# Prompt pooling of a hybrid decoder layer: from banded matmuls to channel-major sums on GpSimd

## What was changed

p of the prompt is now made by channel (`PT`, weights stationary, 512 tokens a chain) and kept in fp32 in `pch`, with the last 16 columns of the block before in front. GpSimd adds shifted columns: 2, then 4, 8 and 16 for the channel groups that need them, and subtracts `win` times p, which VectorE makes (`PW`). The factor 1/win goes into the pooling weights; the first 16 tokens get a correction factor. The banded products stay for the sample tile alone (`WIN4`). In the lists of the engines, `Q` is split by half and stands between the score groups `S`, with `PT` behind them; some other entries move too. The state output of the prompt is written transposed.

```diff
-            def P(t, parts=(0, 1)):
...
-                ins = chain(b[:, 0:256], lambda k: hT[:, k, t * 128:(t + 1) * 128], lambda k: w[:, k, 0:256], 8, 4 * parts[0], 4 * parts[-1] + 4)
+            def PT(j, ft, parts=(0, 1)):
...
+                ins = chain(b[:, :], lambda k: w[:, k, ft * 128:(ft + 1) * 128], lambda k: hT[:, k, c0:c1], 8, 4 * parts[0], 4 * parts[-1] + 4)
...
# tensor_program, blocks 0 and 1
-            for t in range(4):
-                P(t, (0,))
-            Q(0, (0,))
-            for t in range(4):
-                P(t, (1,))
-            Q(0, (1,))
-            WIN(0)
+            for part in range(2):
+                PT(0, 0, (part,))
+                PT(0, 1, (part,))
+                Q(0, 0, (part,))
+                Q(0, 1, (part,))
...
             V(4)
             T(5)
-            P(4)
+            spatial_bias()
             V(5)
             T(6)
-            P(5)
+            MIX(0, 0)
+            MIX(0, 1)
             T(7)
             V(6)
-            spatial_bias()
-            MIX(0, 0)
-            MIX(0, 1)
-            P(6)
             MIX(0, 2)
+            MIX(0, 3)
             V(7)
...
# tensor_program, block 2
+            U(2, 0)
             KV()
-            V(11)
+            U(2, 1)
             T(12)
             S(0, 0)
-            WIN(2)
-            U(2, 0)
+            Q(2, 0)
             S(0, 1)
-            U(2, 1)
+            Q(2, 1)
             AV(0, 0)
+            PT(2, 0)
             MIX(2, 0)
             AV(0, 1)
+            PT(2, 1)
...
# scalar_program
-                up(fn(pr[:, 0:256], place[("p", t)][:, 0:256], AF.Identity), "phi", t)
+                    up(fn(pch[:, ft, 0:16], pch[:, ft, 512:528], AF.Identity), "pch", j, ft, "old")
...
+                up(fn(pch[:, ft, 16:528], place[("p", j, ft)][:, :], AF.Identity), "pch", j, ft)
...
# vector_program
-                up(tt(pr[:, 256:512], b[:, 0:256], pr[:, 0:256], ALU.subtract), "plo", t)
...
-                    up(copy(pm[:, ft, c0:c1], place[("win", j, ft)][:, 0:c1 - c0]), "pm", j, ft)
+                up(ts(pw_of[j][ft], pch[:, ft, 16:528], wcol[:, ft:ft + 1], None, ALU.mult), "pw", j, ft)
...
# gpsimd_program
+            def SUMS(j, ft, steps=(2, 4, 8, 16)):
+                a, b, p, pw = sumA, sumB_of[j], pch[:, ft, :], pw_of[j][ft]
...
+                    up(tt(a[:, 0:526], p[:, 2:528], p[:, 1:527], ALU.add), "sums", j, ft, 2)
...
+                    up(tt(b[:, 0:524], a[:, 2:526], a[:, 0:524], ALU.add), "sums", j, ft, 4)
...
+                    up(tt(a[:, 0:520], b[:, 4:524], b[:, 0:520], ALU.add), "sums", j, ft, 8)
...
+                    up(tt(b[64:128, 0:512], a[64:128, o:o + 512], a[64:128, o - n:o - n + 512], ALU.add), "sums", j, ft, 16)
...
+                    tt(pm[0:64, ft, c0:c1], a[0:64, o:o + 512], pw[0:64, :], ALU.subtract)
+                    up(tt(pm[64:128, ft, c0:c1], b[64:128, 0:512], pw[64:128, :], ALU.subtract), "pm_p", j, ft)
...
             rstd(4)
+            SUMS(0, 0)
             rstd(5)
+            SUMS(0, 1, (2,))
             rstd(6)
+            mask(0)
+            SUMS(0, 1, (4,))
             rstd(7)
-            mask(0)
-            load("kv")
+            SUMS(0, 1, (8, 16))
             MIX(0, 0)
...
# sync_program
-            dma(sp.dma_start(out=bnd[:, B_CUR:B_SC], in_=cb[:, B_CUR:B_SC]), "d_bnd")
```

More of the change, by code:

```diff
@@ L16 @@
 SPLITS = [(0, 436), (436, 872), (872, 1308), (1308, 1744), (1744, 2176)]
-C_MASK, C_GV, C_PS, C_END = 0, 128, 132, 134
-B_ID, B_CUR, B_PREV, B_FST, B_SC, B_SS, B_END = 0, 128, 640, 704, 832, 1344, 2368
+C_MASK, C_GV, C_PS, C_IW, C_LW, C_FC, C_END = 0, 128, 132, 134, 136, 138, 170
+B_ID, B_SC, B_SS, B_END = 0, 128, 640, 1664
 class Marks:
@@ L107, in write_program @@
         prs = xlo16[:, 7680:8192]
-        prt = [CRf[:, i * 512:512 + i * 512] for i in range(5)]
+        pch = CRf[:, 0:2112].bitcast(F32).rearrange("p (f c) -> p f c", f=2)
         bnds = CRf[:, 2560:4096]
@@ L129, in write_program @@
         pscol = cstt[:, C_PS:C_PS + 2]
+        iwcol = cstt[:, C_IW:C_IW + 2]
+        wcol = cstt[:, C_LW:C_LW + 2]
+        first = cstt[:, C_FC:C_FC + 32].rearrange("p (f c) -> p f c", f=2)
         bnd = sb("bnd", [128, B_SC + 64], BF16)
         ones = bnd[:, B_SC:B_SC + 64]
+        sumA = sb("sumA", [128, 528], F32)
+        sumB_of = [pm[:, 0, 1024:2080].bitcast(F32)] * 2 + [Xlo[:, 1024:1552]] * 2
+        pw_of = [(CRf[:, 2112:3136].bitcast(F32), pm[:, 1, 1024:2048].bitcast(F32))] * 2 + [(Xlo[:, 1552:2064], Xlo[:, 2064:2576])] * 2
+        srow = xst[2][:, 640:896]
         identb = bnd[:, B_ID:B_ID + 128]
@@ L352, in bc @@
[L352 to L387, removed]
@@ new lines, in PT @@
+                if 0 in parts:
+                    take(("p", j, ft), ("pch", j, ft))
+                    if j == 0 and ft == 0:
+                        pe.wait_ge(*at(*w_mark("pq", 0)))
+                if 1 in parts and j == 0 and ft == 0:
+                    pe.wait_ge(*at(*w_mark("pq", 1)))
+                b = place[("p", j, ft)]
+                ins = chain(b[:, :], lambda k: w[:, k, ft * 128:(ft + 1) * 128], lambda k: hT[:, k, c0:c1], 8, 4 * parts[0], 4 * parts[-1] + 4)
+                if 1 in parts:
+                    up(ins, "mm_pt", j, ft)
@@ new lines, in P4, with Q @@
+            def P4():
+                w = W("pq")
+                b = take(("p4",), ("p4", "rows"))
+                up(chain(b[:, 0:256], lambda k: hT[:, k, 2048:2176], lambda k: w[:, k, 0:256], 8, 0, 8), "mm_p4")
+            def Q(j, ft, parts=(0, 1)):
+                w = W("pq")
+                c0, c1 = hcols(j)
+                if j >= 3 and ft == 0:
+                    for t in btiles(j):
+                        pe.wait_ge(*at(HT_BY[t], t))
+                if 0 in parts:
+                    take(("q", j, ft), ("q", j, ft))
+                b = place[("q", j, ft)]
+                ins = chain(b[:, 0:c1 - c0], lambda k: w[:, k, 256 + ft * 128:256 + (ft + 1) * 128], lambda k: hT[:, k, c0:c1],
+                            8, 4 * parts[0], 4 * parts[-1] + 4)
+                if 1 in parts:
+                    up(ins, "mm_q", j, ft)
@@ new lines, in WIN4 @@
+            def WIN4():
+                pe.wait_ge(*at("p4", "lo"))
+                pe.wait_ge(*at("sth", "lo"))
+                pe.wait_ge(*at("d_bnds"))
+                for ft in range(2):
+                    b = take(("win", ft), ("pm", 4, ft))
+                    terms = [(prs[:, hl * 256:hl * 256 + 256], bnds[:, 0:512]) for hl in range(2)] + \
+                            [(sth[0:120, c, hl, :], bnds[0:120, 512 + c * 512:1024 + c * 512]) for c in range(2) for hl in range(2)]
+                    for ti, (lh, tab) in enumerate(terms):
+                        for hh in range(2):
+                            g = 2 * ft + hh
+                            ins = mm(b[hh * 64:(hh + 1) * 64, 0:128], lh[:, g * 64:(g + 1) * 64], tab[:, g * 128:(g + 1) * 128], ti == 0, ti == len(terms) - 1)
+                    up(ins, "mm_win", ft)
@@ L634, in tensor_program @@
             U(1, 1)
+            T(9)
             MIX(1, 0)
-            T(9)
             U(1, 2)
@@ L641, in tensor_program @@
             MIX(1, 2)
+            PT(1, 0)
             MIX(1, 3)
-            P(8)
             T(11)
[L646 to L649, removed]
+            PT(1, 1)
+            V(8)
+            V(9)
             TM(0)
-            V(8)
+            V(10)
             TM(1)
-            V(9)
-            V(10)
+            V(11)
+            U(2, 0)
             KV()
-            V(11)
+            U(2, 1)
             T(12)
             S(0, 0)
-            WIN(2)
-            U(2, 0)
+            Q(2, 0)
             S(0, 1)
-            U(2, 1)
+            Q(2, 1)
             AV(0, 0)
+            PT(2, 0)
             MIX(2, 0)
             AV(0, 1)
+            PT(2, 1)
+            MIX(2, 1)
             U(2, 2)
-            MIX(2, 1)
+            MIX(2, 2)
             U(2, 3)
-            MIX(2, 2)
             MIX(2, 3)
-            P(12)
             S(1, 0)
-            P(13)
-            P(14)
+            Q(3, 0)
             S(1, 1)
-            P(15)
-            Q(3)
+            Q(3, 1)
             AV(1, 0)
+            PT(3, 0)
             AV(1, 1)
+            PT(3, 1)
             V(12)
@@ L685, in tensor_program @@
             V(15)
-            Q(4)
-            P(16)
+            Q(4, 0)
+            Q(4, 1)
+            P4()
             V(16)
-            WIN(3)
-            WIN(4)
+            WIN4()
             U4()
@@ L810, in V, with PT, P4 @@
                 up(fn(gv_of[t][:], place[("v", t)][:, :], AF.Gelu_apprx_tanh), "gv", t)
[L812 to L816, removed]
-                up(fn(pr[:, 0:256], place[("p", t)][:, 0:256], AF.Identity), "phi", t)
+            def PT(j, ft):
+                act.wait_ge(*at("mm_pt", j, ft))
+                if j:
+                    act.wait_ge(*at("pm_p", j - 1, ft))
```

(240 more changed lines are left out.)

67 lines of the change are left out of this document (18 added, 49 removed).

## The computation

```python
h = rmsnorm(x, g_mix)
u, v, p, q, gate_logits = jnp.split(h @ w_in, cuts, axis=-1)   # widths 512, 512, 256, 256, 3072
a = chunk_spatial_gate(gelu(u), layernorm(gelu(v), g_v, b_v), w_s, b_s) @ w_out_a
# multiscale_pool, per channel group of 64 with window win = 2, 4, 8, 16:
#   mean over the trailing win tokens (fewer at the prompt's start) minus the token itself,
#   then a 64 x 64 linear map per group and a scale
pooled, pool_tail = multiscale_pool(pool_prev, p, start_pos, w_pool, pool_scale)
b = pooled @ w_out_b
c = memory_attend(q, mem_k, mem_v) @ w_out_c                    # 4 heads, 256 memory tokens
x = x + (sig(g_a) * a + sig(g_b) * b + sig(g_c) * c) @ w_o
x = x + square(relu(rmsnorm(x, g_ffn) @ w_up)) @ w_down
# returned besides y: pool_tail, the last 15 rows of p, and other states
```

## The kernel as it stood

| | before |
|---|---|
| median of 3 runs | 925.58 us |
| profiled execution, its own time / its span | 925.71 us / 923.9 us |
| TensorE (PE) busy | 905.3 us, 98% |
| VectorE (DVE) busy | 386.6 us, 42% |
| ScalarE (ACT) busy | 309.0 us, 33% |
| GpSimd (POOL) busy | 262.9 us, 28% |
| chain that ended last | PE 94%, ACT 2%, DMA 1%, issue 1%, DVE 1% |

### Its profile

How to read it: one execution, slowest core, us unless ns; L and a number is a source line. 1 busy time by engine, 2 the same in 40 slices (tenths; PEclk the granted TensorE clock), 3 DMA queues, 4 the chain that set the end, 5 groups by cost and what they waited for, 6 DMA issues and landing times.

```text
span 923.9 us, 15092 instructions; the slowest of 8 cores (922.9 to 924.1 us)
## 1 busy us (share of the span) xinstructions
PE 905.3 (98%) x5169; PEld 462.5 (50%) x5169; DVE 386.6 (42%) x643; ACT 309.0 (33%) x541; POOL 262.9 (28%) x285
## 2 busy tenths in 40 slices
PE   8999899999999999999999999999999999999996
PEld 3556464445555555544555444554445544455443
DVE  4686572332422222349432443224431244321576
ACT  4447947854222222224333001330013300133333
POOL 3253316242433344424343001230013300133112
PEclk9999999999999999999999999999999999999998
DMA  9983687041961222197720505005041050310133
GB/s 189 249 237 71 118 143 138 1 68 25 232 106 28 46 48 42 45 241 117 121 41 1 92 1 86 6 1 92 1 73 20 1 92 1 59 34 1 69 160 159
DMA packets 37942, 75.15 MB, mean 81 GB/s; under 512 B 23134, under 2 KB 24157, under 8 KB 34414
## 3 DMA queue, kind: packets, MB, share of 16 engines
q0 software_dynamic: 6480, 37.75, 25.4%
q1 hardware_dynamic: 31100, 36.15, 14.1%
q10 hardware_dynamic: 290, 0.30, 0.1%
HBM read 94.49 MB, written 10.22 MB: 113 GB/s over the span
## 4 chain that ended last, share of the span: by engine, by line
PE 94%; ACT 2%; DMA 1%; issue 1%; DVE 1%; POOLq 0%; POOL 0%; ACTq 0%; DVEq 0%
PE bank L276 93%; DMA slot<-wpk 1%; ACT L777 1%; PE bank L295 1%; ACT X L777 0%; DMA X<-x 0%; ACT CR L777 0%; DVE X L1057 0%; ACT fA L777 0%; DVE X L1049 0%; POOLq L79 0%; DVE wpbd L1053 0%; POOL stats L1478 0%; DVE hT L1057 0%; DVE fA L1057 0%
## 5 line engine op out<-in xcount | busy, mean ns | idle before, releaser
L276 PE MATMUL bank<-hT,slot 128*128 128x436 bf16 (+3 forms) x2480 | 466.6, 347 | 1.6 <-ACT X L777 1.0
L276 PEld LDWEIGHTS bank<-hT,slot 128*128 128x128 bf16 x2480 | 239.0, 98 | 214.0 <-issue 4.5
L276 PE MATMUL bank<-slot,CR 128*128 128x512 bf16 (+1 forms) x1384 | 296.3, 377 | 0.0
L777 ACT ACTIVATE fA<-bank 128x436 f32<-128x436 f32 (+2 forms) x208 | 111.3, 543 | 321.7 <-PE bank L276 307.8
L276 PEld LDWEIGHTS bank<-slot,CR 128*128 128x128 bf16 x1384 | 135.4, 98 | 159.7
L1057 DVE SCALAR_TENSOR_TENSOR X<-bank,stats,X 128x512 f32<-128x512 f32 (+1 forms) x137 | 102.3, 747 | 118.4 <-PE bank L276 118.4
L777 ACT ACTIVATE fW<-bank 128x436 f32<-128x436 f32 (+2 forms) x103 | 54.8, 534 | 165.8 <-PE bank L276 157.3
L1478 POOL TENSOR_TENSOR CR<-fA 128x436 bf16<-128x436 f32 (+1 forms) x69 | 67.5, 980 | 106.8 <-ACT fA L777 104.1
L1049 DVE TENSOR_TENSOR CR<-fA 128x436 bf16<-128x436 f32 (+1 forms) x51 | 32.8, 646 | 115.8 <-ACT fA L777 115.8
L1049 DVE TENSOR_TENSOR fA<-bank,fA 128x436 f32<-128x436 f32 (+1 forms) x77 | 42.8, 604 | 83.3 <-PE bank L276 83.2
L777 ACT ACTIVATE CC<-X 128x1024 bf16<-128x1024 f32 (+2 forms) x36 | 36.3, 1009 | 81.3 <-DVE X L1049 42.0
(11 more groups left out here) (111 smaller groups left out, 474.2 us busy)
## 6 DMA issues: line engine op xcount, KB each, us to landing
slot<-wpk POOLq DMA_DIRECT2D x27, 1024.0 KB, 12.3
X<-x SPq DMA_DIRECT2D x30, 512.0 KB, 8.4
y<-hT SPq DMA_DIRECT2D x16, 512.0 KB, 2.6
slot<-wpk POOLq DMA_DIRECT2D x6, 512.0 KB, 13.1
X<-x POOLq DMA_DIRECT2D x4, 512.0 KB, 19.8
CR<-ck POOLq DMA_DIRECT2D x4, 512.0 KB, 10.2
CR<-cv POOLq DMA_DIRECT2D x4, 512.0 KB, 12.8
CR<-mem SPq DMA_DIRECT2D x2, 512.0 KB, 6.3
```

The source lines that it names most:

```text
L276: return pe.matmul(out, lhsT=lhsT, rhs=rhs, start=first, stop=last)
L777: return act.activation(out=out, in_=in_, func=func, **kw)
```

## On the chip

Run time went up by 2.0%.

The kernel after the change takes 945.86 us (median of 4 runs); the ratio to before is 1.0205, with a 95% interval of 1.0173 to 1.0238. The profiled execution took 945.98 us with a span of 944.4 us. The forecast was 920.5 us. All times from here on are medians over the fast runs: in some runs of any kernel the cores of one half of the chip had a lower granted clock, and these slow runs are left out, so that a time can lie up to about 1 us under the one that an expectation quotes.

A forecast was written before the change was run, and what follows sets the result against it. TensorE was taken to bound the kernel (busy 98% of the span, 94% of the chain of waits). 925.6 - 6.3 (pooling products) + 2.3 (waiting) - 1.0 (table loads) = 920.6, rounded to 920.5 us; range 914 to 925.

The forecast's parts named there:

- The gain side of the sum: On TensorE 6.3 us saved by dropping four prompt-pooling products, plus about 1.0 us from fewer ScalarE table loads.
- the four banded products: TensorE's four prompt-pooling products, each 64 or 68 matmuls, taking 1.6 us of timeline; removing them saves 6.3 us.
- table loads: ScalarE drops some loads of 1.28 us in the stretch from 89 us, giving back about 1 us.
- The wait for the attention probabilities: One of TensorE's small waits up to 225 us, 1.2 us, named beside the table-load gain.
- GpSimd has the room: GpSimd can take about 50 us of sums, 12.5 us a block, though it also makes row norms TensorE's transposes need.
- the bill of the waiting: Block 0: TensorE waits 2 to 2.5 us for row 5's delayed norm, entered as 2.3 us, so block 0 earns almost nothing.
- the norm of row 5: Block 0 on GpSimd: made at 37.6 us before, expected at about 39 to 40 behind the first sums of 5 us.
- The opposite case: GpSimd's sums, held by doubled waits on itself, also delay norms and gates in blocks 1 to 3, some 3 us each: 929 us.

## Afterwards

### Why the prediction was wrong

The main cause is the occupation of GpSimd's list. GpSimd got 52.5 us of sums up to 151 us, and runs them in order with the small operations that feed TensorE's transposes, mixes and scores: the row norms, the statistics of v, the copies of the spatial weights and the gates. With the sums left out and all else kept, the kernel took 920.3 us; with them it took 945.9 us; with short operations that hold the list about as long (54.2 us of busy time) and move almost no data, 944.1 us. So 25.6 us come with the sums, and all but 1.8 us of that with their time in the list. (Of that time an estimated 5 us is itself a lengthening of six additions, which the short operations imitate.)

Point by point:

- The gain side of the sum holds as a total. The forecast counted 6.3 us for the four banded products, at 1.6 us each, and 1.0 us for table loads. Without the sums the kernel took 0.62% less than before (0.47 to 0.78%), 5.7 us, while TensorE's waits up to 225 us were 3.0 us longer than before (12.1 against 9.1). No run shows the two terms singly. The wait for the attention probabilities (1.2 us) went as forecast, with four table loads fewer.
- That an fp32 operation of 512 columns takes about 1.25 us on GpSimd, and that 50 us come, was right: 52.5 us.
- "GpSimd has the room" was the wrong inference. It had the room by busy share (82.7 us of the first 225 before the change, 126.3 after), but an engine that runs in order, with something waited for every few microseconds, has room only between these moments.
- The step that failed is the bill of the waiting: "2 to 2.5 us of waiting there, so block 0 earns almost nothing", and nothing for blocks 1 to 3. With the sums of block 0 alone the kernel took 929.2 us, so block 0 costs 8.9 us, and the other blocks cost 16.7 us more. The prediction followed one operation, the norm of row 5, and took the delay to end there. It expected that norm at 39 to 40 us; it came at 41.6, since the norm of row 4 came at 34.6 us and not at the estimated 33.5 (the trace before has it at 34.96 us), and the first sums took 6.5 us and not 5. That alone is a small miss. But the next norms, the mask and the gates stand behind the sums too, and VectorE and TensorE, in order themselves, carry each delay on: with the sums of block 0 alone the transposes of rows 5, 8 and 11 began 3.4, 5.6 and 8.5 us later than without any sums.
- The opposite case was named (sums that delay norms and gates in blocks 1 to 3), but priced at some 3 us a block, 929 us in all, and its time lay outside the range. It priced blocks 1 to 3 at about half of what they cost, and block 0 stayed at a quarter.
- Not counted at all: the clock. TensorE's granted clock averaged 0.94 over the first 145 us, against 0.99 before and 1.00 without the sums. It fell below full speed in stretches behind pauses: from 100 to 120 us, behind a standstill of 4.1 us, it was 0.75, and a chain of eight matmuls took 3.59 us instead of 1.90, as at the lower of the two levels, 1.2 GHz. Behind pauses of 2.1 and 2.5 us one such chain each took 3.0 us; behind another of 3.3 us the clock stayed at full speed, so not every pause costs clock. Between the kernels with and without sums TensorE's waits up to 225 us differ by 17.5 us (29.6 and 12.1), and the times by 25.6 us; the clock of 0.94 against 1.00 over 145 us is an estimated 8.7 us, which is about the rest; part of it falls inside the waits.

The rival cause, that both engines lengthen each other's instructions while they run at the same time, is real but small. VectorE's row normalisation took 1.3 us alone, 2.0 us four times beside the sums, and 4.1 us once beside products of the gates; yet with narrow operations in the same places the kernel gained 1.8 us, and in a list with the sums moved back 2.8 us. It matters most where an improved order makes the two engines overlap: with the mask of block 1 moved ahead of the last sums, the copy behind it came 5.8 us earlier, but four operations of VectorE then took 4.8 us beside the sums instead of 1.9, and the kernel gained 3.7 us where 5 to 11 were expected. The Trainium skill, GPSIMD Engine Reference, section "Key points", says that GpSimd shares its SBUF interfaces with VectorE, with contention where VectorE's instruction has two SBUF inputs or runs in a two-port mode. The traces agree for the first kind: the row normalisation, with two SBUF inputs, is the one that took up to 4.1 us. The four operations that grew from 1.9 to 4.8 us have one SBUF input; no row shows in which mode they ran.

Moving the sums in the list is no cure by itself: with the sums of blocks 0 and 1 behind the small operations the kernel took 939.8 us, still 1.5% above before. Whether the remaining 20 us can be had back by other places, finer pieces or part of the sums on VectorE was not tried.

### What to carry to other kernels

An engine at 28% busy is not free if others wait for its small operations: list what it produces for the critical engine, with the times at which each is due, and fit new work into the gaps between, not into the mean. A delay on an engine that runs in order must be followed through everything behind it in its own list and in the lists of those that wait for it. Work taken off a saturated TensorE can be worth less than the pauses that its replacement makes, since some pauses also cost clock.

### What the runs showed of the hardware

- On GpSimd an fp32 operation on 64 partitions takes as long as one on 128: 1.1 to 1.3 us for the subtractions on 64 x 512, 1.27 us for products on 128 x 512. So the two halves of one subtraction took up to 2.5 us together.
- Sixteen columns still cost 0.2 us there, and the wait on its own result about 0.2 us more.
- Beside GpSimd's work VectorE's normalisation of 128 x 1024 took up to 4.1 us (1.27 alone), and GpSimd's own additions up to 2.1 us (1.05 at their shortest). The longest, 4.1 us, came beside products of the gates, and took 3.9 us also when the sums were short operations.
- The Trainium skill, GPSIMD Engine Reference, section "Engine selection", gives two-input elementwise work as about twice as slow on GpSimd as on VectorE. The trace before agrees: 1.27 us there, 0.69 us on VectorE, for 128 x 512 in fp32.
